# Gate and up products of a decoder block's FFNs by seven block products in place of eight

### Which function is being tuned?

```python
def swiglu(x, w1, w3, w2):
    return (jax.nn.silu(x @ w1) * (x @ w3)) @ w2          # D_FF = 2816

def reference(x, ...):
    h = x
    h = h + 0.5 * swiglu(rmsnorm(h, ffn1_norm), ffn1_w1, ffn1_w3, ffn1_w2)
    u = rmsnorm(h, mix_norm)
    u_pool, q, k, v, g = split(u @ w_in)                  # 5 x 512 columns
    a = pool_mixer(u_pool, pool_w, pool_scale)            # windows 2, 4, 8, 16
    b = retention(q, k, v, g, ret_norm)                   # 4 heads of 128, chunks of 128
    h = h + concatenate([a, b]) @ w_out
    h = h + 0.5 * swiglu(rmsnorm(h, ffn2_norm), ffn2_w1, ffn2_w3, ffn2_w2)
    return rmsnorm(h, final_norm)
```

### What does the change do?

The gate and up products of a block are taken as one product of a 2x2 block matrix of tokens and features (two tiles of 512 tokens by two halves of the 1,024 features) with a 2x2 block matrix of weights (the same halves by w3 and w1), in the form of Winograd with seven products of four matmuls each. What it takes:

- VectorE forms four sums of token blocks once per FFN and pair (`forms`), over 128x2048 bf16 each.
- GpSimd forms four sums of weight blocks (`weight_forms`, 128x512 bf16 each) whenever a block comes as a cast; the two ring slots of a block then hold seven quarters, which are stored and later loaded in that form (512 KB and 384 KB, where it was one slot of 512 KB). Blocks with an odd number are stored at their second use. The ring has seven slots.
- The seven products share five PSUM banks: partial sums are copied from one bank to another or to SBUF by ScalarE (`Copy`), and added by VectorE. The state product of the retention moves to bank 4.
- To make room, only two norm gains are held at a time and loaded again when needed. The retention's output gain is folded into the output projection's weights by ScalarE at the first tile, and GpSimd's product with it, once per chunk, goes.
- The first FFN's gate products begin once both tiles of the first pair are transposed, and each further half of an FFN that has no retention beside it waits for the last addition of the half before.

```diff
-NSTREAM = 80
-NS = 6
+NSTREAM = 124
+NS = 7
+GA = 1536
...
-        xnT = sb("xnT", [128, KC, 2 * T], BF)
+        xnT = sb("xnT", [128, 7, 4, T], BF)
+        xnT_k = xnT[:].rearrange("p q k t -> p (q k) t")
...
+        psA = [psum[0], psum[1]]
+        psB = [psum[2], psum[3]]
+        psC = psum[7]
+        psKV = psum[4]
...
-        stage_base = {"a1": 0, "b1": 22, "in": 33, "wo": 43, "a2": 47, "b2": 69}
+        stage_base = {"a1": 0, "b1": 44, "in": 55, "wo": 65, "a2": 69, "b2": 113}
...
+            def product(bank, w, quarter, first):
+                for k in range(4):
+                    r = e.matmul(out=bank[:], lhsT=w[:, k * 128:(k + 1) * 128], rhs=xnT[:, quarter, k, :],
+                                 start=(first and k == 0), stop=(k == 3),
+                                 skip_group_check=not first)
+                return r
+
+            def quarters(p, ff, f, second):
+                return need("a2" if ff else "a1", p, 2 * f + second)[:].rearrange("p (q c) -> p q c", q=4)
+
+            def finish_block(p, ff, f):
+                u = unit(p, ff, f)
+                e.wait_ge(s_add7, u + 1)
+                product(psA[u % 2], quarters(p, ff, f, 1)[:, 2, :], 3, False).then_inc(s_P3, 1)
+
+            def gate_block_a(p, ff, f):
+                u = unit(p, ff, f)
+                A, B = psA[u % 2], psB[u % 2]
+                k = sum_no.get(("a2" if ff else "a1", p, f))
+                forms = ffn_no(p, ff) * 4
+                w = quarters(p, ff, f, 0)
                 if f in F0:
-                    n = norm_no["n2" if ff else "n1", 2 * p + sub]
                     for tt in range(NTT):
-                        wait_xT(e, n, tt)
-                w = need("a2" if ff else "a1", p, f)[:].rearrange("p (a k f) -> p a k f", a=2, k=KC)
-                for half in range(2):
-                    if u >= 2:
-                        if half == 0:
-                            e.wait_ge(s_silu, u - 1)
-                        else:
-                            e.wait_ge(s_act, u - 1)
-                    for kc in range(KC):
-                        r = e.matmul(out=psum[2 * (u % 2) + half][:], lhsT=w[:, half, kc, :],
-                                     rhs=xnT[:, kc, sub * T:(sub + 1) * T], start=(kc == 0), stop=(kc == KC - 1))
-                    r.then_inc(s_pa, 1)
-
-            def down_half(p, ff, half):
+                        wait_xT(e, norm_no["n2" if ff else "n1", 2 * p], tt)
+                if u >= 2:
+                    e.wait_ge(s_act1, u - 1)
+                if u < 2:
+                    product(B, w[:, 0, :], 0, True)
+                product(A, w[:, 0, :], 0, True).then_inc(s_P1, 1)
+                if f in F0:
+                    e.wait_ge(s_T, forms + 1)
+                if k is not None:
+                    e.wait_ge(s_sum, 4 * k + 1)
+                if u >= 1:
+                    e.wait_ge(s_add2, u)
+                product(psC, w[:, 3, :], 4, True).then_inc(s_P7, 1)
+                if f not in F0:
+                    finish_block(p, ff, f - 1)
+                if f in F0:
+                    e.wait_ge(s_T, forms + 4)
+                if k is not None:
+                    e.wait_ge(s_sum, 4 * k + 3)
+                if u >= 2:
+                    e.wait_ge(s_cB, u - 1)
+                product(A, w[:, 1, :], 5, False).then_inc(s_P6, 1)
+
+            def gate_block_b(p, ff, f):
+                u = unit(p, ff, f)
+                A, B = psA[u % 2], psB[u % 2]
+                w, v = quarters(p, ff, f, 0), quarters(p, ff, f, 1)
+                e.wait_ge(s_c7, u + 1)
+                k = sum_no.get(("a2" if ff else "a1", p, f))
+                if k is not None:
+                    e.wait_ge(s_sum, 4 * k + 4)
+                product(psC, w[:, 2, :], 6, False).then_inc(s_P4, 1)
+                product(B, v[:, 0, :], 1, False).then_inc(s_P2, 1)
+                e.wait_ge(s_c2, u + 1)
+                product(A, v[:, 1, :], 2, False).then_inc(s_P5, 1)
...
+                if ffn_no(p, ff) or half:
+                    e.wait_ge(s_h, h_down(p, ff, half, 0, 0) - 1)
+                for f in blocks_of(half):
+                    gate_block_a(p, ff, f)
+                    gate_block_b(p, ff, f)
...
+            def silu_gate1(p, ff, f):
+                u = unit(p, ff, f)
+                e.wait_ge(s_add7, u + 1)
+                e.activation(out=g1_t[u % 2][:], in_=g1_t[u % 2][:], func=AF.Silu).then_inc(s_silu1, 1)
+
+            def block_a(p, ff, f):
+                u = unit(p, ff, f)
                 if u >= 2:
-                    e.wait_ge(s_act, u - 1)
-                e.activation(out=silu_t[u % 2][:], in_=psum[2 * (u % 2)][:], func=AF.Silu).then_inc(s_silu, 1)
+                    e.wait_ge(s_P1, u + 1)
+                    e.wait_ge(s_act0, u - 1)
+                    e.activation(out=psB[u % 2][:], in_=psA[u % 2][:], func=AF.Copy).then_inc(s_cB, 1)
+                e.wait_ge(s_P7, u + 1)
+                if u >= 2:
+                    e.wait_ge(s_act1, u - 1)
+                e.activation(out=g1_t[u % 2][:], in_=psC[:], func=AF.Copy).then_inc(s_c7, 1)
+                if f not in F0:
+                    silu_gate1(p, ff, f - 1)
+                e.wait_ge(s_P6, u + 1)
+                if u >= 1:
+                    e.wait_ge(s_act0, u)
+                e.activation(out=g0_t[:], in_=psA[u % 2][:], func=AF.Copy).then_inc(s_c2, 1)
+
+            def block_b(p, ff, f):
+                u = unit(p, ff, f)
+                e.wait_ge(s_add2, u + 1)
+                e.activation(out=g0_t[:], in_=g0_t[:], func=AF.Silu).then_inc(s_silu0, 1)
+                if f + 1 in (FH[0], NF):
+                    silu_gate1(p, ff, f)
...
+            def forms(ff_no):
+                X11, X21, X12, X22, T3, T2, T4 = (xnT[:, q, :, :] for q in range(7))
+                e.tensor_tensor(out=T3, in0=X22, in1=X12, op=ALU.subtract).then_inc(s_T, 1)
+                e.wait_ge(s_T, 4 * ff_no + 1)
+                e.tensor_tensor(out=X12, in0=X12, in1=X11, op=ALU.subtract).then_inc(s_T, 1)
+                e.wait_ge(s_T, 4 * ff_no + 2)
+                e.tensor_tensor(out=T2, in0=X22, in1=X12, op=ALU.subtract).then_inc(s_T, 1)
+                e.wait_ge(s_T, 4 * ff_no + 3)
+                e.tensor_tensor(out=T4, in0=X21, in1=T2, op=ALU.subtract).then_inc(s_T, 1)
...
+            def gated1(p, ff, f):
+                u = unit(p, ff, f)
+                e.wait_ge(s_silu1, u + 1)
+                e.wait_ge(s_P3, u + 1)
+                e.tensor_tensor(out=actT[:, f % FH[0], T:2 * T], in0=g1_t[u % 2][:],
+                                in1=psA[u % 2][:], op=ALU.mult).then_inc(s_act1, 1)
+
+            def block_a(p, ff, f):
+                u = unit(p, ff, f)
+                if f not in F0:
+                    gated1(p, ff, f - 1)
+                e.wait_ge(s_c2, u + 1)
+                e.wait_ge(s_P4, u + 1)
+                e.tensor_tensor(out=g0_t[:], in0=g0_t[:], in1=psC[:], op=ALU.add).then_inc(s_add2, 1)
...
+            def block_b(p, ff, f):
+                u = unit(p, ff, f)
+                e.wait_ge(s_c7, u + 1)
+                e.wait_ge(s_P5, u + 1)
+                e.tensor_tensor(out=g1_t[u % 2][:], in0=g1_t[u % 2][:], in1=psA[u % 2][:],
+                                op=ALU.add).then_inc(s_add7, 1)
+                e.wait_ge(s_silu0, u + 1)
+                e.wait_ge(s_P2, u + 1)
+                e.tensor_tensor(out=actT[:, f % FH[0], 0:T], in0=g0_t[:],
+                                in1=psB[u % 2][:], op=ALU.mult).then_inc(s_act0, 1)
...
+            def weight_forms(p, ff, f):
+                stage = "a2" if ff else "a1"
+                k = sum_no[stage, p, f]
+                n = place[stage, p, 2 * f]
+                a = ring[n % NS][:].rearrange("p (q c) -> p q c", q=4)
+                b = ring[(n + 1) % NS][:].rearrange("p (q c) -> p q c", q=4)
+                e.wait_ge(cast_sem[n % NS], 16 * n_cast[n])
+                e.wait_ge(cast_sem[(n + 1) % NS], 16 * n_cast[n + 1])
+                e.tensor_tensor(out=a[:, 3, :], in0=a[:, 0, :], in1=a[:, 1, :], op=ALU.subtract).then_inc(s_sum, 1)
+                e.tensor_tensor(out=b[:, 1, :], in0=a[:, 1, :], in1=a[:, 2, :], op=ALU.add).then_inc(s_sum, 1)
+                e.wait_ge(s_sum, 4 * k + 2)
+                e.tensor_tensor(out=a[:, 1, :], in0=a[:, 2, :], in1=a[:, 3, :], op=ALU.subtract).then_inc(s_sum, 1)
+                e.wait_ge(s_sum, 4 * k + 3)
+                e.tensor_tensor(out=b[:, 2, :], in0=b[:, 0, :], in1=a[:, 1, :], op=ALU.subtract).then_inc(s_sum, 1)
+
+            formed = [0]
+            to_form = list(sum_no)
+
+            def form_upto(m):
+                while formed[0] < len(to_form):
+                    stage, p, f = to_form[formed[0]]
+                    if place[stage, p, 2 * f] + 1 >= m:
+                        return
+                    formed[0] += 1
+                    weight_forms(p, stage == "a2", f)
...
+                    form_upto(m - 4)
```

(57 more changed lines are left out.)

481 lines of the change are left out of this document (270 added, 211 removed).

### What did one profiled run look like?

One profiled execution on the slowest core, in us unless ns is written; L12 is line 12 of the kernel. 1 busy time (PEld: TensorE's weight loads), 2 busy tenths in 40 slices (PEclk: granted clock), 3 DMA queues, 4 the chain that ended last, 5 costly groups with the idle time before them and its releaser, 6 DMA issues.

```text
span 2316.1 us, 32806 instructions; the slowest of 8 cores (2307.0 to 2316.1 us)
## 1 busy us (share of the span) xinstructions
PE 2258.8 (98%) x10824; PEld 1037.3 (45%) x10824; DVE 934.6 (40%) x1476; ACT 669.1 (29%) x1334; POOL 233.9 (10%) x295
## 2 busy tenths in 40 slices
PE   6999999999999999999999999999999999999998
PEld 3444444444444444444444444444444444444443
DVE  3123634335422273434632236434355434562224
ACT  3102353044210245215321124511523502531012
POOL 1000300220000030020000004003003003000000
PEclk9999999999999999999999999999999999999999
DMA  9977945564886879343542247535356245254122
GB/s 223 235 174 160 157 118 127 122 157 119 171 200 143 192 167 285 104 116 108 130 140 74 85 124 198 193 97 142 91 129 163 87 110 137 82 125 157 64 88 95
DMA packets 228835, 323.69 MB, mean 140 GB/s; under 512 B 154688, under 2 KB 159424, under 8 KB 228672
## 3 DMA queue, kind: packets, MB, share of 16 engines
q1 hardware_dynamic: 212880, 269.01, 39.9%
q0 software_dynamic: 13824, 49.85, 13.2%
q10 hardware_dynamic: 1968, 2.73, 0.5%
HBM read 277.00 MB, written 58.72 MB: 145 GB/s over the span
## 4 chain that ended last, share of the span: by engine, by line
PE 91%; DVE 3%; DMA 2%; issue 2%; POOL 1%; SPq 0%; ACT 0%; DVEq 0%; POOLq 0%; ACTq 0%
PE ps L333 52%; PE ps L348 25%; PE ps L504 5%; PE ps L359 5%; PE ps L368 2%; DMA ring<-wf 1%; DMA h<-x 1%; DVE mix_t L909 1%; DVE h L854 1%; DVE PT L906 1%; POOL qs L1176 0%; DVE btok L904 0%; POOL qsin L1174 0%; PE ps L442 0%; PE ps L463 0%
## 5 line engine op out<-in xcount | busy, mean ns | idle before, releaser
L333 PE MATMUL ps<-xnT,ring 128*128 128x512 bf16 x5632 | 1228.3, 380 | 1.1 <-DVE xnT L860 1.1
L333 PEld LDWEIGHTS ps<-xnT,ring 128*128 128x128 bf16 x5632 | 549.9, 98 | 658.4 <-issue 5.6
L348 PE MATMUL ps<-ring,actT 128*128 128x512 bf16 x2816 | 610.4, 379 | 0.0
L868 DVE TENSOR_TENSOR actT<-silu,ps 128x512 bf16<-128x512 f32 x352 | 241.6, 686 | 823.0 <-PE ps L333 740.9
L622 ACT ACTIVATE silu<-ps 128x512 f32<-128x512 f32 x352 | 210.0, 597 | 884.4 <-PE ps L333 883.6
L348 PEld LDWEIGHTS ps<-ring,actT 128*128 128x128 bf16 x2816 | 275.7, 98 | 332.1
L876 DVE SCALAR_TENSOR_TENSOR h<-ps,h 128x512 f32<-128x512 f32 x256 | 177.0, 691 | 336.3 <-PE ps L348 336.0
L359 PE MATMUL ps<-ring,xmT 128*128 128x512 bf16 x1024 | 233.3, 387 | 9.7 <-DMA ring<-wf 9.7
L359 PEld LDWEIGHTS ps<-ring,xmT 128*128 128x128 bf16 x1024 | 100.3, 99 | 130.9 <-issue 20.0
L1159 POOL DMA_DIRECT2D ring<-wf x95 | 50.6, 535 | 718.0 <-PE ps L333 339.7
L559 ACT ACTIVATE xnb<-h 128x1024 bf16<-128x1024 f32 x80 | 84.0, 1050 | 124.5 <-DVE h L876 62.5
(11 more groups left out here) (67 smaller groups left out, 920.4 us busy)
## 6 DMA issues: line engine op xcount, KB each, us to landing
ring<-scr SPq DMA_DIRECT2D x281, 512.0 KB, 4.3
ring<-wf POOLq DMA_DIRECT2D x95, 512.0 KB, 8.6
scr<-ring SPq DMA_DIRECT2D x80, 512.0 KB, 6.8
h<-x SPq DMA_DIRECT2D x32, 512.0 KB, 14.2
y<-h SPq DMA_DIRECT2D x32, 512.0 KB, 6.2
mix_t<-x SPq DMA_DIRECT2D x16, 512.0 KB, 5.2
gain<-gains ACTq DMA_DIRECT2D x4, 512.0 KB, 12.9
rope<-c_rope SPq DMA_DIRECT2D x8, 256.0 KB, 4.0
```

The costliest lines, as they stand in the source:

```text
L333: r = e.matmul(out=psum[2 * (u % 2) + half][:], lhsT=w[:, half, kc, :], rhs=xnT[:, kc, sub * T:(sub + 1) * T], start=(kc == 0), stop=(kc = ...
L348: r = e.matmul(out=psum[4 + row % 4][:], lhsT=actT[:, f, row * 128:(row + 1) * 128], rhs=w[:, m % 4, :], start=(f == 0), stop=(f == nf - 1))
L868: e.tensor_tensor(out=actT[:, f % FH[0], sub * T:(sub + 1) * T], in0=silu_t[u % 2][:], in1=psum[2 * (u % 2) + 1][:], op=ALU.mult).then_inc ...
```

### How fast was the old version?

| | |
|---|---|
| time, median of 3 runs | 2330.22 us (2321.06 to 2607.05) |
| span of the profiled execution, slowest core | 2316.1 us (cores: 2307.0 to 2316.1) |
| TensorE busy | 2258.8 us, 98% of the span |
| VectorE busy | 934.6 us, 40% |
| ScalarE busy | 669.1 us, 29% |
| GpSimd busy | 233.9 us, 10% |
| granted TensorE clock | 9 tenths or more in all 40 slices |
| chain that ended last | TensorE 91% (L333 52%, L348 25%), VectorE 3%, DMA 2% |
| read from and written to HBM | 277.00 MB and 58.72 MB |

### Did it help?

The kernel now needs 4.0% more time.

The changed kernel takes 2418.74 us, median of 4 runs (2415.16 to 2603.05), and is slower by 4%: the ratio to the kernel before is 1.0395, 95% interval 1.034 to 1.0451. In some executions of any kernel the cores of one half of the chip have a lower granted clock and take some per cent longer; the ratio leaves such executions out, the medians and ranges do not. The forecast was 2,288 us, with 2,340 us as the upper end.

A forecast was written before the change was run, and what follows sets the result against it. TensorE, busy for 98% of the span, was taken as the bound. Removing matmuls saves 153 us and the added costs take back 115, leaving 38 us: 2,288 us forecast, range 2,235 to 2,340.

The forecast's parts named there:

- The saving itself: Gate and up products on TensorE: 28 matmuls for 32 per block, 704 fewer over 176 blocks, saving 153 us on the path.
- The price of a cast block: GpSimd's sums, two issues and the slot-freeing product form a ring of about 7.1 us per block coming as a cast.
- all-cast stages: The 44 gate and up blocks of the two stages that are all casts gain nothing: 44 us given back.
- the first stage and the start: DMA already 99% busy, three and a half blocks held ahead, start waiting for eight rows and their forms: 18 us lost.
- strongest way to the other side: Sums, casts and slots form a longer ring, say 9 us per cast block: 2,415 us; slower by over 2%: 0.09.
- The blocks of the second use: The 22 other blocks that come as casts gain about 0.5 us less each: 11 us.
- Beside the retention: In eight stages, ScalarE's table loads and VectorE's window sums leave little room for the added passes: 15 us lost.
- The token forms: VectorE's four chained sums before each FFN's second product, 1.1 to 2.7 us each, partly hidden: 20 us in all.
- waits for the last additions ahead of gate stages: Waits for the last additions ahead of eight stages: 7 us lost.

### Why was the prediction wrong?

**The main cause.** The change is slower because a gate block that comes as a cast now goes through cast, four sums and store in a ring that holds three and a half blocks, and each link waits for the one before: a slot may be cast into again only when its store has landed, the store may start only when the sums are done, and the next block's sums stand behind the waiting cast in GpSimd's order. With ready gate weights in HBM in the form of the sums (random numbers of the same sizes), and everything else of the change in place, the kernel takes 2288.72 us instead of 2418.74: 0.987 of the kernel before instead of 1.040.

**The saving itself: right.** Taking 28 matmuls for 32 in each of 176 blocks was to save 153 us. In the last gate stage of the program, where nothing is cast and no retention runs, ten blocks take 59.8 us instead of 69.1; with their last four matmuls, which come behind the first down products, that is 60.7, and so the saving of 8.6 us for 40 matmuls but for 0.2.

**The price of a cast block: wrong, and this is the step that failed.** I said that such a block is a ring of four sums, two issues and the product that frees the slot, 7.1 us (the terms add up to 7.2), so that the all-cast stages would gain nothing. The terms were about right (a sum took 1.19 to 1.23 us where 1.27 to 1.36 was assumed), but the ring had another member, the store of the summed slot, which landed 4.8 and 5.7 us after its issue in the second FFN's first stage. Before, a slot was also stored before its next use, but the ring then held six blocks, and no sum stood between cast and store. Measured were 8.9 us per block (106 us for 12) and 9.0 (108 us), and 8.1 and 8.2 us in the stages of ten. Against the matmuls saved, the four all-cast stages lost 106 us, where I had put 44 us, and 18 us more for the first stage and the start. Of the 106 us, 54 were left with the sums moved ahead, 61 with the stores moved away, 18 with both, and 3 with ready weights.

- Moving the sums of a block ahead of the cast issue that waits for the store gave 2378.58 us, 40 us less, though no instruction was taken away.
- Moving the stores to the second use took the second FFN's first stages from 108 and 82 us to 91 and 77, and put 24 us on the 12 blocks of the stage that received them, together with six more casts and their sums. In that kernel 12 cast blocks took 91 us without stores and 110 with them.
- With both, those first stages took 80 and 64 us with all their sums, 6.4 to 6.7 us per block. So GpSimd's arithmetic, 4.7 us of each block, wasn't too slow for these stages; the store and the order put it on the path. The kernel as a whole took 2385.48 us, as the cost came back in the stages that received the stores.
- With the weight sums cut to 16 of 512 columns from the eighth block on, and the stores left in place, the kernel still took 2369.59 us. One turn of store, issue and next store took 9.7 us almost without arithmetic, where it had taken 9.5 to 11.0 with it.

My "strongest way to the other side" was this one, at 9 us per cast block and 2,415 us, and being slower by over 2% was given a chance of 9%. The price per block was good and the chance too low; that the total came so near is partly luck, as 34 us of the miss lies in down products and projections, which that way doesn't name. The function that frees a slot waits for the store's semaphore, and that wait was not put into the sum.

**The blocks of the second use: 11 us forecast and 56 lost.** Half of these come as casts, and these are the ones that are stored. 25 of the 56 us stayed with ready weights; two of the four stages run beside the retention, which is the next point. Of the other 31 us, 25 went with the weight sums cut to 16 of 512 columns, stores in place, and 9 with the sums moved ahead. So in these stages it was the sums more than the stores that held TensorE up.

**Beside the retention: right in kind, too small in size.** I gave 15 us for ScalarE's table loads and VectorE's window sums. Six stages beside the retention without any cast lose 34 us, which makes about 46 for all eight, an estimate. In four blocks of each, ScalarE is busy for all but 0.3 us of 7.5, two table loads of 1.28 us among them, and TensorE waits 0.6 us for its copy between banks each time. With ready weights, and the root of the retention's output statistics that asks for the tables left out, seven of the eight stages were 3.4 to 4.1 us shorter, and the span 22 us. What makes up the rest of the 46 us stays open; VectorE's window sums were not tested by themselves.

**The token forms, VectorE's four sums of token blocks: right.** One took 1.23 us over 2,048 columns (1.1 to 2.7 was estimated), and TensorE waited 17 us for them in all, where 20 were forecast (what the clock lost after these waits is not in the 17).

**What was not in the sum.** Down products, projections and output projections lost 41 us beyond the products moved into them, where 7 us were forecast for waits for the last additions ahead of gate stages. Those waits came to 11.1 us (seven of 1.6). Another 13.7 us, in three waits, are down products that wait for VectorE's additions. And 8.2 us are a term that I put at nothing: ScalarE now scales the output projection's weights by the retention's gain at the first tile, and TensorE waits for it, here before and after:

```profile
PE ps L504 <- ACT ring L698: 1.7, 1, 1.7
...
PE ps L588 <- ACT ring L817: 9.9, 2, 5.8
```

38 of the 41 us stay with ready weights; I didn't take them apart further. And the clock: this core's mean was 0.976 of full speed instead of 0.994, so 58 us of full speed were withheld over the span (2.4% of 2418.9) instead of 14 (0.6% of 2316.1). With ready weights it was 0.986.

### What carries over to other kernels?

When work is added to a buffer between its load and its release, walk the whole round trip of one slot (load, work, write-back, last reader, next load), with the landing time of each DMA in it, and look for the shorter loop that one engine's program order makes of it: here store, cast issue, three sums and the next store moved one block per turn, in 9.5 to 11.0 us. The busy time of the engine that does the work (23% of the span here) says little. In an engine's program order, put work whose inputs are already there ahead of an issue that waits for a slot. An engine with 40% of the span busy, as ScalarE after the change, may still be full in the few microseconds where it must answer, so a new step for it is to be counted inside its densest stretch, table loads included.

### What was not expected of the hardware?

- One set of the token forms met GpSimd's sums in time, at the start of the second FFN. Three of VectorE's four passes then took 1.98 to 1.99 us instead of 1.23, and three of GpSimd's four 1.95 to 2.12 us instead of 1.16; TensorE waited 4.3 us for the last form there, and 2.7 us in the kernel with ready weights. Both have two inputs in SBUF. The Trainium skill, "SBUF — State Buffer", section "Who interferes with whom", says that a VectorE instruction with two SBUF inputs contends with a GpSimd instruction that reads SBUF; the trace agrees.
- A pass over 128x2048 bf16 took VectorE 1.225 us, and one over 128x512 f32 from PSUM 0.69 us: 0.60 and 1.34 ns per column. The Trainium skill, "VectorE: DVE Perf Modes", section "The perf-mode tier table (the rule you actually need)", gives 1224 ns for this pass in bf16, twice the rate of one with an operand in PSUM; the trace agrees. GpSimd took 1.16 us for 128x512 bf16, nearly the time of VectorE for four times as much.
- In the changed kernel the granted clock fell to half speed (1.2 instead of 2.4 GHz) for 3.4 to 10.2 us some twenty times, mostly after TensorE had stood still for 2 to 8 us. The first stage had a mean of 0.94 and the second FFN's first 0.92, where the same stages had 0.98 and 1.00 before. A wait thus costs more than its length: in the window from 678 to 787 us TensorE is idle for 27 us, and at 0.92 of the clock the rest is slower too.
- A DMA transpose held SyncE's queue for 1.2 us at the median, and up to 8.9 us, where a plain issue took 0.32 us. Four in a row (1.4, 1.8, 5.1 and 1.9 us) stood ahead of a store on the path, 10.6 us in all.
